# Turning the last hidden tile of an expert after one unit of the down projection instead of three

## What was changed

The constant LAST_TURN (2) goes away. In a pass, TensorE turns the last pair's hidden tile after the first unit of w2 (unit 28) instead of after the third (unit 30). ScalarE's copy of its high part and VectorE's subtraction of its low part come after their work on unit 31 instead of their work on unit 33 (which in a small pass is an unsplit unit, so there after unit 32's). The same is done in small and wide passes.

```diff
-LAST_TURN = 2
...
@@ TensorE, expert_pass: for q in range(PAIRS)
                             None if not wide and 2 * PAIRS + q in UNSPLIT else here("low", 2 * PAIRS + q))
-                    if q == LAST_TURN:
+                    if q == 0:
                         turn_hidden(PAIRS - 1)
...
@@ ScalarE, expert_pass
                 for q in range(2 * PAIRS + AHEAD, MOE_UNITS):
                     high(q)
-                    if q == 2 * PAIRS + AHEAD + LAST_TURN:
+                    if q == 2 * PAIRS + AHEAD:
                         keep_hidden(PAIRS - 1)
...
```

## What the kernel has to compute

```python
def moe_swiglu(h, w_router, w1, w3, w2):
    top_logit, top_idx = lax.top_k(logits, TOP_K)
    gates = jax.nn.softmax(top_logit, axis=-1)
    ...
    def expert_block(args):
        xblk, e = args
        return (jax.nn.silu(xblk @ w1[e]) * (xblk @ w3[e])) @ w2[e]
    yb = lax.map(expert_block, (xb, block_e)).reshape(n_rows, d)
    return jnp.zeros_like(h).at[tok].add(yb * gate[:, None])
```

## The kernel as it stood

| | |
|---|---|
| time, median of 3 runs | 2685.26 us (2684.95 to 2685.99) |
| profiled execution, its own time | 2685.26 us |
| span of the profiled execution | 2683.4 us, 47116 instructions |
| TensorE busy | 2596.7 us (97%) |
| VectorE busy | 1818.3 us (68%) |
| ScalarE busy | 1436.7 us (54%) |
| granted clock of TensorE, mean | 0.991 |
| weight queue | 572.89 MB, 54.7% of 16 engines' span |

### Profiler output for the unedited kernel

How to read it: one execution, slowest core, us unless ns; L and a number is a source line. 1 busy time by engine, 2 the same in 40 slices (tenths; PEclk the granted TensorE clock), 3 DMA queues, 4 the chain that set the end, 5 groups by cost and what they waited for, 6 DMA issues and landing times.

```text
span 2683.4 us, 47116 instructions
## 1 busy us (share of the span) xinstructions
PE 2596.7 (97%) x18358; PEld 2047.8 (76%) x18358; DVE 1818.3 (68%) x2625; ACT 1436.7 (54%) x2065; POOL 0.2 (0%) x4
## 2 busy tenths in 40 slices
PE   8999999999999999999999999999999999999997
PEld 6787777888788888867877898678887666666665
DVE  4876575445422233358766757998989899899897
ACT  5534375223422222355344645677777777777775
POOL 0000000000000000000000000000000000000000
PEclk9999999999999999999999999999999999999998
DMA  7010273224222223210114445999999999999996
GB/s 289 2 50 33 92 263 134 95 102 173 71 102 94 94 95 126 102 56 2 50 48 158 158 174 209 370 407 347 363 355 404 402 414 416 413 420 412 415 421 272
DMA packets 80149, 577.21 MB, mean 215 GB/s; under 512 B 8800, under 2 KB 10208, under 8 KB 10208
## 3 DMA queue, kind: packets, MB, share of 16 engines
q1 hardware_dynamic: 79680, 572.89, 54.7%
q10 hardware_dynamic: 288, 1.74, 0.2%
HBM read 573.54 MB, written 1.05 MB: 214 GB/s over the span
## 4 chain that ended last, share of the span: by engine, by line
PE 73%; DVE 13%; issue 7%; ACT 5%; DMA 1%; DVEq 0%; ACTq 0%; SPq 0%
PE bank L595 69%; DVE weights_low L2798 3%; DVE more_weights_low L2798 2%; ACT weights_high L1641 2%; PE bank L856 2%; ACT arena L1641 1%; DMA ring<-wstream 1%; PE bank L1277 1%; DVE arena L3087 1%; ACT more_weights_high L1641 1%; DVE weights_low L2401 1%; DVE arena L2713 1%; PE bank L1533 1%; PE bank L707 0%; DVE arena L3094 0%
## 5 line engine op out<-in xcount | busy, mean ns | idle before, releaser
L1641 ACT ACTIVATE arena<-bank 128x512 f32<-128x512 f32 (+3 forms) x578 | 275.1, 491 | 721.3 <-PE bank L595 632.0
L1641 ACT ACTIVATE weights_high<-ring 128x1024 fp32r<-128x1024 f32 (+1 forms) x345 | 467.7, 1364 | 239.5 <-PE bank L595 233.6
L2401 DVE TENSOR_TENSOR weights_low<-ring,weights_high 128x1024 fp32r<-128x1024 f32 x220 | 266.6, 1223 | 399.4 <-ACT weights_high L1641 399.4
L595 PE MATMUL bank<-h_low,weights_high 128*128 128x512 f32 (+1 forms) x960 | 346.4, 361 | 0.0
L2798 DVE TENSOR_TENSOR weights_low<-ring,weights_high 128x2048 fp32r<-128x2048 f32 x125 | 284.5, 2283 | 28.0 <-ACT weights_high L1641 27.3
L595 PE MATMUL bank<-arena 64*64 64x64 f32 (+5 forms) x4944 | 268.1, 242 | 15.6 <-DVE arena L2616 4.5
L595 PEld LDWEIGHTS bank<-arena 64*64 64x64 f32 (+3 forms) x4944 | 226.3, 143 | 43.1 <-issue 15.8
L2798 DVE TENSOR_TENSOR more_weights_low<-arena,weights_high 128x2048 fp32r<-128x2048 f32 x87 | 198.7, 2284 | 16.9 <-ACT weights_high L1641 16.0
L595 PEld LDWEIGHTS bank<-h_low,weights_high 128*128 128x128 f32 x960 | 181.3, 189 | 27.2
L1641 ACT ACTIVATE weights_high<-arena 128x2048 fp32r<-128x2048 f32 x87 | 166.1, 1909 | 24.4 <-PE bank L595 16.2
L595 PE MATMUL bank<-weights_high,tokens_high 128*128 128x512 f32 x544 | 177.7, 414 | 1.0 <-DVEq L2954 1.0
(11 more groups left out here) (342 smaller groups left out, 5113.2 us busy)
## 6 DMA issues: line engine op xcount, KB each, us to landing
ring<-wstream SPq DMA_DIRECT2D x369, 1024.0 KB, 6.3
arena<-wstream SPq DMA_DIRECT2D x171, 1024.0 KB, 7.8
xT<-xin SPq DMA_DIRECT2D x2, 1024.0 KB, 6.6
cn<-consts SPq DMA_DIRECT2D x1, 1576.0 KB, 22.0
sm<-small SPq DMA_DIRECT2D x1, 1568.0 KB, 24.4
sm<-small ACTq DMA_DIRECT2D x1, 1568.0 KB, 11.1
out<-hT SPq DMA_DIRECT2D x2, 512.0 KB, 3.0
cn<-consts ACTq DMA_DIRECT2D x1, 130.0 KB, 2.9
```

The lines of the kernel that those rows point to most:

```text
L595: return nc.tensor.matmul(o, lhsT, rhs, start=first, stop=last)
L1641: return nc.scalar.activation(o, i, func, **kw)
L2401: step(vx.tensor_tensor(ring_low[:, u % RING, cols], ring[:, u % RING, cols], wh[:, j % 4, :].bitcast(F32), ALU.subtract), "weights low", j)
```

## A guess before measuring

In small passes TensorE (busy 103.35 of 106 us) and DMA (share 1.01) were taken as nearly full. Of 1.2 us lateness about 0.6 us came through, six times giving 4 us on 2685.3 us: 2689.0 us, range 2685.0 to 2696.0.

## Measured

Run time went up by 0.85%.

| | before | after |
|---|---|---|
| time, median | 2685.11 us | 2707.57 us |
| ratio, 95% interval | | 1.0085 [1.0067, 1.0103] |
| profiled execution, its own time | 2685.26 us | 2703.83 us |
| span of the profiled execution | 2683.4 us | 2702.0 us |
| granted clock of TensorE, mean | 0.991 | 0.987 |

The change costs 22 us, 0.85%. No engine got more work to do; TensorE's busy time grew by 5.1 us because part of the same work ran slower.

A forecast was written before the change was run, and what follows sets the result against it.

The forecast's parts named there:

- TensorE would stand still for about 3.3 us: Small pass, ahead of the moved transposes: TensorE waits about 3.3 us for VectorE to write the last hidden tile.
- nothing would be lost in the wide passes: Two wide passes: the hidden tile is ready sooner there, so no loss was counted.
- this stall costs TensorE's time and nothing else: Small pass, after the stall: only TensorE's lateness, about 1.2 us, and its effect on weight loads were counted.
- half of the lateness would be absorbed by the weight loads: Small pass, weight loads: of 1.2 us lateness about 0.6 us comes through, six times that being 4 us.
- The forecast of the lateness itself: Small pass, TensorE behind the transposes: about 1.2 us late after the 3.3 us stall and the time it gets back.
- the waits it replaces would give back about 2.1 us: Behind the transposes: the 1.04 us wait for unit 31's low half goes, about as much again from waits and overlap around it.
- a gap in the queue: Weight loads: next issue slips from 2312.1 to about 2315.4, the earlier load lands at 2316.5; gap well under 1 us.
- there are six small passes: Passes of the kernel: six of the eight experts' passes are small, so the loss per pass was taken six times.
- The strongest way to the other side: Small passes: nothing absorbs the lateness, six times 1.2 to 1.6 us, 2693 to 2695 us; chance of slower 0.42.

## Looking back

### Why the prediction was wrong

The main cause: the two transposes of the last hidden tile now stand in front of w2's second unit of products in TensorE's order, and TensorE reaches them about 3.2 us before VectorE has written that tile. TensorE stands still in each of the seven small passes (those with 64 slots of tokens), and the change takes 22 us (2685.11 to 2707.57 us). Moving only the transposes, with ScalarE's copy and VectorE's subtraction of that tile left where they were, brings the whole of it: 2705.44 us, against 2684.06 us for the kernel before beside it. About half of the loss is TensorE being late, and half is its clock: with matmuls of constants in the gap, so that TensorE was just as late but no longer idle, the changed kernel took 2694.46 us, 10.4 us over those 2684.06 us (0.39%, interval 0.25% to 0.52%), and the other 12 us of its loss were gone. The traces say the same of a single pass: from TensorE's first product of w2's first unit to its first of the sixth it took 11.57 us before, 12.97 us with the gap filled, and 14.46 us with the transposes moved alone.

Point by point:

- **That TensorE would stand still for about 3.3 us: right.** The trace shows 3.23 us in every one of the six later small passes. It was read from the old trace as the distance between the start of the next unit's work (2309.95), which is where the one unit left ahead of the transposes is through, and the end of VectorE's write of the hidden tile (2313.22).
- **That nothing would be lost in the wide passes (128 slots): right.** The two wide passes together took 0.1 us more.
- **That this stall costs TensorE's time and nothing else: wrong, and the largest miss.** The sum knew only how late TensorE would be; a fall of the clock was a term that it put at nothing, without a reason. In the changed kernel's pass around 2210 us TensorE went idle at 2207.7, the granted clock fell to 0.50 (1.2 GHz) between 2209.5 and 2210.0, and it came back between 2216.0 and 2216.5, 5 us and more into the work. That was the longest of its falls. Four products that take 1.18 us took 2.06 us. In the profiled run a fall came in five of seven small passes, which cost 3.2 us each on average, against 2.0 us in the two others; with the transposes moved alone it came in all seven, at 2.84 us a pass, against 1.41 us with the gap filled. With the transposes moved alone TensorE worked at the half clock for 2.9 to 3.4 us in each small pass, 22.5 us in all, so by an estimate from these rows the full clock would have saved half of that, 11.2 us; measured, that kernel is 11.0 us over the filled one. The forecast had a clock of 1.00 in its rows and held it for given. Of a clock that depends on what TensorE has just done, the Trainium skill tells in "TensorE: Matmul & The Clock Gate", section "Part 1: The HAM clock gate (the "warmup" mystery)": "the default state is throttled, and activity releases the throttle." The traces agree: 1.00 with TensorE busy, and 0.50 in twelve of the fourteen small passes in which it had been idle for 3.1 to 3.2 us. With idle stretches of at most 1.42 us (half the change) and at most 0.48 us (the hidden tile made sooner) at the same place no fall was seen.
- **That half of the lateness would be absorbed by the weight loads, 0.6 us of 1.2 us a pass: wrong.** With the gap filled, TensorE was 1.40 us late at w2's sixth unit, and the whole pass was 1.41 us longer: nothing was absorbed. The forecast of the lateness itself was near, as a sum; that the waits it replaces would give back about 2.1 us wasn't traced wait by wait (TensorE's waits for low halves give back 1.1 us a pass). The half taken off had no row behind it. It rested on a gap in the queue of "well under 1 us". In the run with the gap filled the DMA share of four windows of 2.5 us around and behind the transposes was 0.99, 0.39, 0.90 and 0.88, which is 2.1 us of an idle queue, against 0.8 us in four windows of the kernel before (0.85, 1.02, 0.84, 0.98). Over the same 35 us of five passes it was 1.6 us against 0.4 us. The difference, 1.1 to 1.3 us, is close to the 1.41 us that a pass lost. Over a whole pass the queue's share was 1.01 before and TensorE was busy 103 of 106 us, so neither has much room to make good what the other lost. Which of the two holds the end wasn't parted.
- **That there are six small passes: wrong.** There are seven, as the marks of the passes in the trace show. It adds a sixth to any loss per pass.
- **The strongest way to the other side, nothing absorbed, six times 1.2 to 1.6 us:** that mechanism is what the filled run shows, with seven times 1.41 us, 10 us. It was named, but given less weight than it deserved, and with it alone the time would have been inside the range. The clock took it out: seven times 2.84 us is 19.9 us, near the 21.4 us by which the kernel with the transposes moved alone was slower.

The earlier copy and subtraction weren't looked at by themselves. Moved alone they cost 6.5 us (2690.66 us), since ScalarE then waits for transposes that come later (0.89 us in one pass) and holds up the halves of w2's fifth unit. Beside the stall they add nothing that can be measured: 1.0085 [1.0067, 1.0103] with them, 1.0081 [1.0066, 1.0097] without. When the hidden tile was made sooner instead, which cut the stall to 0.48 us, 10 us of the loss stayed (2694.30 us); how much of that is the new order and how much the earlier copies stays open.

Half the change, transposes and copies one unit earlier instead of two, took 2687.59 us (0.14% more). Its stall of 1.42 us mostly replaces a wait of 1.04 us that TensorE had anyway behind the transposes, and by w2's sixth unit TensorE is no later than before (11.57 us in both). So the loss doesn't grow in proportion to the stall. At about the length of the wait that it replaces it is nearly free; of the 1.8 us by which the whole change's stall is longer, 1.4 us counted; and where the clock fell the loss was about twice that.

### What to carry to other kernels

An instruction that waits for another engine, put into an in-order queue, holds up all that stands behind it: before moving one forward, read in the old trace when its input is written, and leave in front of it as much independent work as lasts until then. A forecast stall of TensorE of some 3 us, as here, must be priced twice, as lateness and as the half clock that may follow it, and the second is tried by filling the gap with matmuls that nobody reads (sized by what one takes in the trace, not by how many are written). Take nothing off for absorption where both TensorE and the DMA queue are full, and count the passes of a loop in the trace, not in the source.

### What the runs showed of the hardware

- The time from TensorE going idle to the fall of its granted clock isn't fixed. In the changed kernel's pass around 2210 us it was 1.9 us: idle from 2207.7, at 0.64 on average in the half microsecond from 2209.5, 0.50 after it, and back 5 to 6 us after the first transposes (2210.94). In the other eleven falls it was 2.5 to 4.6 us, and the clock was back 2.9 to 4.8 us after the transposes' start. Two of the twelve came when TensorE was at work again: in the changed kernel's pass around 2321 us the clock fell 1.4 us after the transposes had started.

```profile
2209.50:2210.00 0.50, 0.00 (x0) 0.00 (x0) 0.50 (x1) 0.50 (x1) 0.00 (x0) 0.64 0.92 377
...
2216.00:2216.50 0.50, 0.50 (x2) 0.35 (x2) 0.00 (x0) 0.50 (x1) 0.00 (x0) 0.53 1.07 131
```

- Stalls of one and the same length, 3.23 us, brought the clock down in some passes and not in others. In the changed kernel two of seven kept it (one is the pass with the transposes at 2429.89, where the next four products took 1.17 us); with the transposes moved alone none did. What decides it stays open.
